# Another order for the tail of the even mixer: GLA's outputs behind the last prompt chunk's scores, two of the sample's pairs between their halves, and another place for the first output weights

## The chip, the cores and the metric

One core of one Trainium2 chip runs the kernel. The metric is the time of one execution on the device in microseconds. The median of three runs before the change is 1467.17 us (1466.62 to 1471.69).

## The reference, cut to what matters

Two layers, all in float32, on 256 prompt tokens and 64 sample tokens that have a cache of 512. Each layer is x + 0.5 FFN, a mixer, x + 0.5 FFN. The change lies in the mixer of layer 0 (`_mix_even`), which runs two kinds of heads and one output projection:

```
q, k, v, qi, ki, wi, qb, kb, vb, rb, ab = _split(h @ w_in, EVEN_SIZES)
...
o_a = _dsa_attention(q, k_all, v_all, qi, wi, ki_all, q_pos, k_pos, rel_bias,
                     min(TOPK_MAX, n_keys // 4), min(Q_BLOCK, L))
...
o_b, s_new = _gla_chunked(qb * (B_KEY_DIM ** -0.5), kb, vb, log_alpha, s0, min(CHUNK, L))
o_b = _rmsnorm(o_b.astype(h.dtype), gla_norm).reshape(bsz, L, B_VW) * jax.nn.silu(rb)
out = jnp.concatenate([o_a.reshape(bsz, L, A_W), o_b], axis=-1) @ w_out
```

Attention has 8 heads of 64 (4 pairs), softmax over selected keys with a relative bias, in blocks of 64 queries: four prompt chunks (0 to 3) and the sample (called 4), whose keys are 512 cached ones and 64 of its own. GLA (gated linear attention) has 4 heads with keys of 64 and values of 128, computed by chunks of 64: an output is a masked product inside the chunk plus a product with the state before it, then an RMS norm, a gain and silu(rb).

## The kernel before, in words

The kernel is written by hand for five engines, each with its own list of instructions; semaphores tie them together, and each engine runs its list strictly in the order written. All activations are kept transposed, features on 128 partitions and T = 320 tokens (256 prompt, 64 sample) along the free dimension. Weight products are float32 in three parts: weights and activations are each split into a high part (rounded, type fp32r) and a low part (the rest), and each block is hi*hi + hi*lo + lo*hi. ScalarE writes high parts, VectorE or POOL (GpSimd) subtracts to get low parts.

The even mixer (`even`, TensorE at L779) projects h in 26 tiles of columns, and then `gla_and_attention` (L874) runs the tail: scores of the chunks, token rows of keys and values, GLA's scores, state updates and outputs, softmax turns and values. Its order is a list of calls at the end of `gla_and_attention` on TensorE (up to `values_sample(3)`), with a matching list on ScalarE and one on VectorE. What each name means:

- `scores(b)` (L921): products of a prompt chunk's queries with its keys, for four pairs of heads, into PSUM banks 6 and 7 for chunk 3. VectorE's `logits(b)` (L2178) adds the bias and takes the row maximum, ScalarE's `exps(b)` (L1574) does the exponential and its sum, VectorE's `probs(b)` (L2212) scales. TensorE's `turn(b)` (L934) transposes the probabilities (chunk 3: banks 3 and 4), ScalarE's `turned(b)` (L1581) copies them to SBUF (`pT`), TensorE's `values(b)` (L947) multiplies by the values, VectorE's `heads_out(b)` (L2219) copies the heads to `oT`.
- the same for the sample by pair: `scores_sample` (L962, all four pairs at once, semaphore `qk_pe` once), `logits_sample(p)` (L2194), `exps_sample(p)` (L1591), `probs_sample(p)` (L2206), `turn_sample(p)` (L973), `turned_sample(p)` (L1596), `values_sample(p)` (L985).
- `gla_outputs` (L904): ten units (2 pairs of heads, 5 chunks) of two products each into PSUM columns 0 to 1279 (banks 0, 1 and half of 2). Each float32 product is two instructions. Then ScalarE's `gla_heads` (L1561) squares and sums, and does the tanh of the gate, VectorE's `gla_norm` (L2157) and ScalarE's `gla_root` (L1570, needs a table load) give the norm, VectorE's `gla_out` (L2166) scales, TensorE's `gla_turns` (L915) transposes, VectorE's `gla_gated` (L2169) multiplies by the gate and signals `ob_ready`.
- `heads_high` (ScalarE, L1602) and `heads_low` (VectorE, L2228) split the heads for the output projection; `project_out` (L683) does for each of 8 column tiles 24 products, GLA's four blocks of heads first and attention's four from the thirteenth product on. It waits for the low parts of GLA's heads (`o_lo` 1), and ahead of the thirteenth product for all (`o_lo` 3), and for the weights (`wo_lo`).
- `split_out` splits the weights of the output projection, a quarter (256 columns, 2048 numbers per partition) at a time, in two halves: the high part by ScalarE (L1475, `copy` is line L1330), the low part of the first quarter by POOL (L2625), of the others by VectorE (L1989). They alternate between two places, `ev_wo[0]` and `ev_wo[1]` (L350). SP (SyncE) loads the raw quarters into two buffers `dn`; the third load waits for the low parts of the first (`load_dn`, L496).

Memory is shared by hand. `ev_wo[0]` lay on GLA's matrices and the cached keys (`RB` from `bd_at + 1024`), and `ev_wo[1]` on the queries and turned probabilities (`RA` from 0 to 4095). `RA` 0 to 2047 holds the queries of chunks 0 to 3, `RB` 0 to 2047 parts of the projected tiles and the token rows of keys, which POOL stores to DRAM (`out_sem` counts eight stores: index keys, values, keys, GLA states). The sample's logits lie over those of chunks 2 and 3: pairs 0 and 1 on chunk 3's, pairs 2 and 3 on chunk 2's.

The order of the sample's banks is `sample_banks = (6, 7, 0, 1)`; pairs 2 and 3 use banks of GLA's outputs and wait for `ob_ready` 4.

Of the kernel before, what the change touches and what calls it, by code (L numbers as in the profile page):

```python
# [114 lines left out]
def build(nc, I, O):  # L115
    with ExitStack() as ctx:
# [227 lines left out]
        def Sg(i):  # L344
# [5 lines left out]
        ev_wo = tuple((rounded(f"ev_wo_hi{i}", at, 2048), rounded(f"ev_wo_lo{i}", at + 2048, 2048))  # L350
                      for i, at in enumerate((RB_at + bd_at + 1024, RA_at)))
# [24 lines left out]
        sample_banks = (6, 7, 0, 1)  # L376

# [208 lines left out]
        def _(pe):  # L586
# [287 lines left out]
            def gla_and_attention():  # L874
# [29 lines left out]
                def gla_outputs():  # L904
# [3 lines left out]
                    for u in range(10):  # L908
# [4 lines left out]
                    ins.then_inc(s["go_pe"], 1)  # L913
# [20 lines left out]
                def turn(b):  # L934
# [27 lines left out]
                def scores_sample():  # L962
                    pe.wait_ge(s["l_done"], 4)
                    for p in range(A_PAIRS):
                        if p == 2:
                            pe.wait_ge(s["ob_ready"], 4)
                        mm(bank(sample_banks[p]), qbd[:, 4, p, :], kcT[:, p, :], start=True, stop=True)
                    for p in range(A_PAIRS):
                        ins = mm(bank(2)[:, p * 64:(p + 1) * 64], qbd[:, 4, p, :], pr[:, T_K + p, TP:T],
                                 start=True, stop=True)  # L970
                    ins.then_inc(s["qk_pe"], 1)

                def turn_sample(p):  # L973
                    pe.wait_ge(s["p_ready"], 5 + p)
                    if p == 0:
                        pe.wait_ge(s["pt_evac"], 4)
                    elif p >= 2:
                        pe.wait_ge(s["pt_evac"], 3 + p)
                    for kt in range(5):
                        w = P if kt < 4 else TS  # L980
                        out = bank(sample_banks[p])[:, kt * P:(kt + 1) * P] if kt < 4 else bank(3 + p % 2)[0:TS, 0:P]
# [3 lines left out]
                def values_sample(p):  # L985
                    pe.wait_ge(s["pt_evac"], 5 + p)
                    if p == 0:
                        pe.wait_ge(s["pv_evac"], 4)
# [4 lines left out]
                    if p == A_PAIRS - 1:  # L993
                        ins.then_inc(s["pv_pe"], 1)
# [16 lines left out]
                gla_outputs()  # L1011
                scores(3)
                values(2)
# [3 lines left out]
                scores_sample()  # L1017
# [1767 lines left out]
```

## Time and profile before

| | |
|---|---|
| runs, median (range) | 1467.17 us (1466.62 to 1471.69) |
| profiled execution, its own time | 1470.07 us |
| its span | 1468.4 us |
| PE (TensorE) busy | 1417.3 us, 97% |
| DVE (VectorE) busy | 882.5 us, 60% |
| ACT (ScalarE) busy | 597.9 us, 41% |
| POOL busy | 368.6 us, 25% |
| mean granted clock of TensorE | 0.978 of full |

PE is TensorE's matmuls, PEld its weight loads, DVE VectorE, ACT ScalarE, POOL GpSimd. Times are microseconds from the start of the span. A float32 product is two MATMUL records. The mean duration of a matmul overlaps its neighbours, so a sequence is timed by its first start and last end, or by the chain, whose pieces don't overlap. PEclk is the granted TensorE clock: 1.00 is 2.4 GHz, 0.50 is 1.2 GHz. The tail of the even mixer is the stretch from about 373 to 439.4, the output projection that from 439.4 to 466.6; two FFNs, the odd mixer and another FFN follow.

### The profile page before, as it was taken

Reading aid. Unit: us, or ns where it says so; the run is one execution under the profiler, and the core shown is the slowest. Engines: PE = TensorE matmul, PEld = TensorE weight load, DVE = VectorE, ACT = ScalarE, POOL = GpSimd, SP = SyncE. Lnnn points to the kernel's source line nnn. Section 1 sums busy time; section 2 is a strip of 40 time slices with the busy share of each in tenths; the row PEclk is TensorE's granted clock in tenths of the full one; section 3 lists DMA queues with packets and bytes.
Section 4 is the critical chain, followed back from the end, with each engine's and each line's share of the span. In section 5 each row is a group of like instructions: output and inputs, shape, how many; then the busy total and the mean of one; then the engine's idle time right before and its main releaser. Section 6 shows DMA issues by size and latency. Waiting matters only on the chain.

```text
span 1468.4 us, 25201 instructions
## 1 busy us (share of the span) xinstructions
PE 1417.3 (97%) x9678; PEld 1384.0 (94%) x9678; DVE 882.5 (60%) x1395; ACT 597.9 (41%) x992; POOL 368.6 (25%) x344
## 2 busy tenths in 40 slices
PE   7999999999869999999999999999999989999998
PEld 7999999998859999999999999989999779999998
DVE  5666555674756666655666655667565446666542
ACT  5333324446543433333433332558433534333322
POOL 4000024765515100012000002637766232000000
PEclk9999999999979999999999999989999999999999
DMA  7655951344302555854555674222212223555751
GB/s 194 177 156 145 286 142 47 115 121 126 115 2 86 160 154 143 221 159 97 143 143 143 180 217 118 61 83 87 87 58 82 83 70 87 164 151 143 187 154 40
DMA packets 324027, 188.21 MB, mean 128 GB/s; under 512 B 10954, under 2 KB 321352, under 8 KB 323964
## 3 DMA queue, kind: packets, MB, share of 16 engines
q1 hardware_dynamic: 322080, 183.22, 45.2%
q0 software_dynamic: 1216, 3.98, 0.9%
q8 instruction: 42, 0.69, 0.2%
q10 hardware_dynamic: 668, 0.15, 0.1%
q14 instruction: 21, 0.17, 0.0%
HBM read 183.22 MB, written 4.11 MB: 128 GB/s over the span
## 4 chain that ended last, share of the span: by engine, by line
PE 90%; DVE 4%; ACT 4%; issue 1%; DMA 0%; ACTq 0%; POOL 0%; DVEq 0%
PE PS L620 21%; PE PS L621 21%; PE PS L622 21%; PE PS L725 2%; PE PS L727 2%; PE PS L726 2%; PE PS L746 2%; PE PS L748 2%; PE PS L747 2%; PE PS L1184 2%; PE PS L1167 2%; PE PS L698 1%; PE PS L699 1%; PE PS L700 1%; DVE RA L2302 1%
## 5 line engine op out<-in xcount | busy, mean ns | idle before, releaser
L620 PE MATMUL PS<-h_hi,w_parts 128*128 128x320 f32 x1408 | 437.4, 311 | 4.5 <-DVE h_lo L1895 2.5
L621 PE MATMUL PS<-h_lo,w_parts 128*128 128x320 f32 x1408 | 435.8, 310 | 0.0
L622 PE MATMUL PS<-h_hi,w_parts 128*128 128x320 f32 x1408 | 435.7, 309 | 0.0
L620 PEld LDWEIGHTS PS<-h_hi,w_parts 128*128 128x128 f32 x1408 | 265.0, 188 | 5.9 <-issue 4.4
L621 PEld LDWEIGHTS PS<-h_lo,w_parts 128*128 128x128 f32 x1408 | 265.1, 188 | 0.3
L622 PEld LDWEIGHTS PS<-h_hi,w_parts 128*128 128x128 f32 x1408 | 265.1, 188 | 0.0
L1330 ACT ACTIVATE w_parts<-gu 128x1024 fp32r<-128x1024 f32 x176 | 176.6, 1050 | 160.5 <-PE PS L622 154.9
L620 PE MATMUL PS<-act_hi,w_parts 128*128 128x320 f32 x704 | 217.7, 309 | 0.0
L622 PE MATMUL PS<-act_hi,w_parts 128*128 128x320 f32 x704 | 217.5, 309 | 0.0
L621 PE MATMUL PS<-act_lo,w_parts 128*128 128x320 f32 x704 | 217.5, 309 | 0.0
L1883 DVE TENSOR_TENSOR w_parts<-gu,w_parts 128x1024 fp32r<-128x1024 f32 x176 | 209.1, 1229 | 3.8 <-ACT w_parts L1330 3.6
L2615 POOL TENSOR_TENSOR w_mix<-gu,w_mix 128x512 fp32r<-128x512 f32 x116 | 151.9, 1321 | 110.2 <-ACT w_mix L1330 109.9
L1330 ACT ACTIVATE w_parts<-dn 128x1408 fp32r<-128x1408 f32 x64 | 84.8, 1372 | 183.5 <-PE PS L622 183.5
L621 PEld LDWEIGHTS PS<-act_lo,w_parts 128*128 128x128 f32 x704 | 132.2, 188 | 0.0
L620 PEld LDWEIGHTS PS<-act_hi,w_parts 128*128 128x128 f32 x704 | 132.2, 188 | 0.0
L622 PEld LDWEIGHTS PS<-act_hi,w_parts 128*128 128x128 f32 x704 | 132.2, 188 | 0.0
L2603 POOL TENSOR_TENSOR RB<-xT 128x320 f32<-128x320 f32 x5 | 3.6, 719 | 484.3 <-DVE xT L1927 469.6
L1441 ACT ACTIVATE rs<-rs 128x320 f32<-128x320 f32 x88 | 41.5, 472 | 203.2 <-DVE rs L1908 203.2
L1883 DVE TENSOR_TENSOR w_parts<-dn,w_parts 128x1408 fp32r<-128x1408 f32 x64 | 118.8, 1896 | 7.5 <-ACT w_parts L1330 7.4
L1914 DVE TENSOR_TENSOR rs<-rs,PS 128x320 f32<-128x320 f32 x88 | 42.9, 488 | 127.6 <-PE PS L622 127.1
L1330 ACT ACTIVATE w_mix<-gu 128x512 fp32r<-128x512 f32 x116 | 71.8, 630 | 115.4 <-PE PS L727 61.0
L1923 DVE TENSOR_TENSOR rs<-PS,RB 128x320 f32<-128x320 f32 x32 | 15.7, 491 | 137.4 <-PE PS L622 137.4
(381 smaller groups left out, 2358.9 us busy)
## 6 DMA issues: line engine op xcount, KB each, us to landing
gu<-in_ffn_w_gate SPq DMA_DIRECT2D x88, 512.0 KB, 4.0
gu<-in_ffn_w_up SPq DMA_DIRECT2D x88, 512.0 KB, 5.2
dn<-in_ffn_w_down SPq DMA_DIRECT2D x32, 1408.0 KB, 7.1
gu<-in_od_w_in SPq DMA_DIRECT2D x32, 512.0 KB, 5.0
gu<-in_ev_w_in SPq DMA_DIRECT2D x26, 512.0 KB, 4.8
dn<-in_ev_w_out SPq DMA_DIRECT2D x4, 1024.0 KB, 5.1
dn<-in_od_w_out SPq DMA_DIRECT2D x4, 1024.0 KB, 5.8
RB<-bias_rows POOLq DMA_DIRECT2D x2, 576.0 KB, 6.1
```

The lines of the kernel that those rows point to most:

```text
L620: mm(out, w_hi, hi, start=first, stop=False)
L621: mm(out, w_hi, lo, start=False, stop=False)
L622: return mm(out, w_lo, hi, start=False, stop=last)
L725: mm(out, w_hi, h_hi[:, k, :], start=(k == 0), stop=False)
L726: mm(out, w_hi, h_lo[:, k, :], start=False, stop=False)
L727: ins = mm(out, w_lo, h_hi[:, k, :], start=False, stop=(k == KT - 1))
L746: mm(out, w_hi, h_hi[:, k, :], start=(k == 0), stop=False)
L1330: return act_(out, in_, ACT.Copy, scale=scale)
L1441: act_(tanh_g[:, slot, :], gated[:, slot, :], ACT.Tanh, scale=0.5).then_inc(tanh_done, 1)
L1883: tt(w_parts[:, slot, 1, w], raw[:, slot, w], w_parts[:, slot, 0, w].bitcast(F32), ALU.subtract)\
L1914: tt(gated[:, slot, :], gated[:, slot, :], bank(2 * slot + 1, T), ALU.mult).then_inc(act_done, 1)
L2615: po.tensor_tensor(mix_parts(n, t)[:, 1, w].rearrange("p (k c) -> p k c", k=4), raw[:, 4 * half:4 * half + 4, :], mix_parts(n, t)[:, 0, w] ...
```

## The change

In the tail of the even mixer:

- TensorE: `scores(3)` goes ahead of GLA's outputs; `gla_outputs` is cut into two halves of five units, with the sample's scores of two pairs between them. These are pairs 2 and 3 (`sample_pairs = (2, 3, 0, 1)` gives the order, since the logits of pairs 2 and 3 lie on chunk 2's, which is turned by then). `scores_sample`, `turn_sample` and the rest take the place e in the order. Each pair's scores signal `qk_pe` by themselves. The last 64 keys' scores of the four go to banks 3, 4, 2 and 2. The other two pairs' scores come behind the turns of the first two.
- ScalarE: the gate's tanh is a step of its own (`gla_tanh`), ahead of chunk 2's copy; `exps(3)` and `exps_sample(0)` ahead of `gla_heads`, `exps_sample(1)` ahead of `gla_root`; the split of the first quarter of weights right behind `gla_root`, with a wait for `qk_pe` 4 beside the one for `out_sem`, and ahead of `turned(3)`. Both `heads_high` of the prompt go ahead of the last two `turned_sample`.
- VectorE: the sample's first two logits ahead of `probs(3)`; GLA's norm behind `probs(3)`; `heads_out(2)`, the first two scalings, gating and `heads_out(3)` in that order.
- `ev_wo[0]`: high part to `RA` 0, low part to `RB` 0; `ev_wo[1]` to the place that `ev_wo[0]` had.
- POOL adds the sample's penalty in the new order of pairs.

```diff
-        ev_wo = tuple((rounded(f"ev_wo_hi{i}", at, 2048), rounded(f"ev_wo_lo{i}", at + 2048, 2048))
-                      for i, at in enumerate((RB_at + bd_at + 1024, RA_at)))
+        ev_wo = tuple((rounded(f"ev_wo_hi{i}", at_hi, 2048), rounded(f"ev_wo_lo{i}", at_lo, 2048))
+                      for i, (at_hi, at_lo) in enumerate(((RA_at, RB_at), (RB_at + bd_at + 1024, RB_at + bd_at + 3072))))
...
+        sample_pairs = (2, 3, 0, 1)
+        def sample_tail(e):
+            return bank((3, 4, 2, 2)[e])[:, TS * (e // 3):TS * (e // 3 + 1)]
...
-                def gla_outputs():
+                def gla_outputs(half):
...
-                    for u in range(10):
+                    for u in range(5 * half, 5 * half + 5):
...
-                    ins.then_inc(s["go_pe"], 1)
+                    if half:
+                        ins.then_inc(s["go_pe"], 1)
...
                     if b in (2, 3):
                         pe.wait_ge(s["pt_evac"], b)
+                    if b == 3:
+                        pe.wait_ge(s["l_done"], 6)
...
+                def scores_sample(e):
+                    p = sample_pairs[e]
+                    if e < 2:
+                        pe.wait_ge(s["l_done"], 4)
+                        pe.wait_ge(s["pt_evac"], 3)
+                    else:
+                        pe.wait_ge(s["ob_ready"], 4)
+                    mm(bank(sample_banks[e]), qbd[:, 4, p, :], kcT[:, p, :], start=True, stop=True)
+                    mm(sample_tail(e), qbd[:, 4, p, :], pr[:, T_K + p, TP:T], start=True, stop=True).then_inc(s["qk_pe"], 1)
...
                 turn(2)
-                gla_outputs()
                 scores(3)
+                gla_outputs(0)
+                scores_sample(0)
+                scores_sample(1)
+                gla_outputs(1)
                 values(2)
                 turn(3)
                 gla_turns()
                 values(3)
-                scores_sample()
                 turn_sample(0)
                 turn_sample(1)
+                scores_sample(2)
+                scores_sample(3)
                 values_sample(0)
+                values_sample(1)
                 turn_sample(2)
-                values_sample(1)
                 turn_sample(3)
                 values_sample(2)
                 values_sample(3)
...
+                def gla_tanh():
                     sc.wait_ge(s["prepared"], 6)
+                    sc.wait_ge(s["su_pe"], 1)
...
                 turned(0)
                 turned(1)
+                gla_tanh()
                 turned(2)
+                exps(3)
+                exps_sample(0)
                 gla_heads()
-                exps(3)
+                exps_sample(1)
                 gla_root()
-                turned(3)
-                exps_sample(0)
-                exps_sample(1)
-                turned_sample(0)
-                exps_sample(2)
-                turned_sample(1)
-                exps_sample(3)
-                turned_sample(2)
+                sc.wait_ge(s["qk_pe"], 4)
                 sc.wait_ge(out_sem, 16 * 8)
                 split_out(DN_EV, 0, ev_wo)
+                turned(3)
+                turned_sample(0)
+                turned_sample(1)
+                exps_sample(2)
+                exps_sample(3)
                 heads_high(slice(4, 8), slice(0, T), (s["ob_ready"], 4))
+                heads_high(slice(0, 4), slice(0, TP), (s["pv_evac"], 4))
+                turned_sample(2)
                 turned_sample(3)
-                heads_high(slice(0, 4), slice(0, TP), (s["pv_evac"], 4))
                 heads_high(slice(0, 4), slice(TP, T), (s["pv_evac"], 5))
                 split_out(DN_EV, 1, ev_wo)
...
-                    if p == 0:
-                        ve.wait_ge(s["qk_pe"], 5)
-                        ve.wait_ge(s["pt_pe"], 4)
+                    p = sample_pairs[e]
+                    ve.wait_ge(s["qk_pe"], (5, 6, 8, 8)[e])
+                    ve.wait_ge(s["pt_pe"], 3 if e < 2 else 4)
...
                 logits(3)
-                heads_out(2)
-                gla_norm()
-                probs(3)
-                gla_out()
-                heads_out(3)
-                gla_gated()
                 logits_sample(0)
                 logits_sample(1)
+                probs(3)
+                gla_norm()
+                gla_out()
+                heads_out(2)
                 probs_sample(0)
+                probs_sample(1)
+                gla_gated()
+                heads_out(3)
                 logits_sample(2)
-                probs_sample(1)
                 logits_sample(3)
                 probs_sample(2)
                 probs_sample(3)
...
-            for p in range(A_PAIRS):
+            for p in sample_pairs:
                 po.tensor_tensor(biasT[:, p, :], biasT[:, p, :], penS, ALU.add).then_inc(s["prepared"], 1)
```

## Rows read from the trace of the kernel before

**Rows 1.** Windows, mixer's tail and output projection: busy us (instructions) per engine.

```profile
core 0: us, PE busy (x) PEld busy (x) DVE busy (x) ACT busy (x) POOL busy (x), PEclk, DMA share, GB/s
395.40:439.40 44.00, 31.00 (x178) 25.59 (x175) 23.69 (x43) 21.91 (x58) 12.19 (x8) 0.82 0.02 7
439.40:444.40 5.00, 5.00 (x19) 5.00 (x20) 3.57 (x4) 1.40 (x2) 0.00 (x0) 0.50 0.69 223
444.40:466.40 22.00, 22.00 (x152) 22.00 (x151) 11.58 (x12) 8.75 (x12) 11.48 (x11) 1.00 0.14 46
...
406.90:413.60 6.70, 4.54 (x22) 4.54 (x23) 3.56 (x4) 3.43 (x5) 0.00 (x0) 0.50 0.01 2
413.70:423.90 10.20, 6.10 (x30) 3.70 (x29) 5.58 (x12) 0.87 (x2) 0.00 (x0) 1.00 0.00 0
```

**Rows 2.** Chain that ended last, 400 to 439: start us, us, what.

```profile
400.10 1.73 PE PS L930 x8
401.82 3.15 PE PS L958 x16
...
411.03 2.13 PE PS L918 x10
413.16 2.11 PE PS L958 x16
...
416.19 1.94 DVE hT L2175 x4
...
418.17 1.98 PE PS L967 x4
420.15 0.85 PE PS L969 x8
...
421.88 0.75 DVE RB L2204
...
423.40 0.75 DVE RB L2204
...
428.31 2.43 PE PS L991 x10
...
432.25 1.90 ACT ev_wo_hi L1330 x2
434.14 1.16 ACT ev_o_hi L1330
435.30 0.65 ACT RA L1330 x2
...
435.99 1.57 PE PS L991 x10
437.56 1.83 issue
```

**Rows 3.** Timeline, VectorE around 395: start us, us, engine, line, operation, count.

```profile
394.92 1.74 DVE L2223 COPY hT<-PS 64x256 f32<-64x256 f32 x4
```

**Rows 4.** Groups by line, 394.5 to 439.3: busy us, mean ns | idle before.

```profile
L911 PE MATMUL PS<-RB 128*128 128x128 f32 x20 | 3.9, 275 | 0.0
...
L1593 ACT ACTIVATE RB<-RB 128x576 f32<-128x576 f32 x4 | 3.1, 771 | 9.9 <-DVE RB L2204 9.9
...
L1564 ACT ACTIVATE RB<-PS 128x128 f32<-128x128 f32 x10 | 2.6, 300 | 3.4 <-PE PS L911 3.4
...
L2209 DVE TENSOR_SCALAR RB<-RB 128x576 f32<-128x576 f32 x4 | 2.1, 520 | 0.1
...
L2166 DVE TENSOR_TENSOR RB<-PS,RB 128x1280 f32<-128x1280 f32 x1 | 1.5, 1492 | 0.0
...
L1572 ACT ACT_TABLE_LOAD x1 | 1.3, 1283 | 0.0
```

**Rows 5.** Two single lines: duration ns min/median/max, first and last start.

```profile
L2230 DVE TENSOR_TENSOR ev_o_lo<-hT,ev_o_hi x3: 414/1648/1778, 435.3 to 440.2; 128x1280 fp32r<-128x1280 f32 x1, 128x1024 fp32r<-128x1024 f32 x1, 128x256 fp32r<-128x256 f32 x1
...
L2625 POOL TENSOR_TENSOR ev_wo_lo<-dn,ev_wo_hi x2: 2346/2966/3585, 433.3 to 435.6; 128x1024 fp32r<-128x1024 f32 x2
```

**Rows 6.** DMA issues of 399 to 406: KB each, us from issue to landing.

```profile
out_s_gla<-RB POOLq DMA_DIRECT2D x1, 128.0 KB, 2.2
```

More of the change, by code:

```diff
@@ L960, in values @@
                     ins.then_inc(s["pv_pe"], 1)
-                def scores_sample():
-                    pe.wait_ge(s["l_done"], 4)
-                    for p in range(A_PAIRS):
[L965 to L971, printed above, removed]
@@ L976, in turn_sample @@
+                def turn_sample(e):
+                    p = sample_pairs[e]
+                    pe.wait_ge(s["p_ready"], 5 + e)
+                    if e == 0:
                         pe.wait_ge(s["pt_evac"], 4)
-                    elif p >= 2:
-                        pe.wait_ge(s["pt_evac"], 3 + p)
+                    elif e >= 2:
+                        pe.wait_ge(s["pt_evac"], 3 + e)
                     for kt in range(5):
                         w = P if kt < 4 else TS
-                        out = bank(sample_banks[p])[:, kt * P:(kt + 1) * P] if kt < 4 else bank(3 + p % 2)[0:TS, 0:P]
+                        out = bank(sample_banks[e])[:, kt * P:(kt + 1) * P] if kt < 4 else bank(3 + e % 2)[0:TS, 0:P]
@@ L992, in values_sample @@
                                  start=(kt == 0), stop=(kt == 4))
-                    if p == A_PAIRS - 1:
+                    if e == A_PAIRS - 1:
                         ins.then_inc(s["pv_pe"], 1)
@@ L1589, in turned, with exps_sample, turned_sample @@
                     ins.then_inc(s["pt_evac"], 1)
-                def exps_sample(p):
-                    sc.wait_ge(s["nmx"], 5 + p)
+                def exps_sample(e):
+                    p = sample_pairs[e]
+                    sc.wait_ge(s["nmx"], 5 + e)
                     act_(logit(4)[:, p, :], logit(4)[:, p, :], ACT.Exp, bias=mx[:, 4, 1, p:p + 1],
                          accum_out=mx[:, 4, 2, p:p + 1]).then_inc(s["exps_done"], 1)
-                def turned_sample(p):
-                    sc.wait_ge(s["pt_pe"], 5 + p)
+                def turned_sample(e):
+                    p = sample_pairs[e]
+                    sc.wait_ge(s["pt_pe"], 5 + e)
                     sc.wait_ge(s["pv_pe"], 4)
-                    copy(pT[:, 0:4, p * P:(p + 1) * P], bank(sample_banks[p]).rearrange("p (k q) -> p k q", k=4))
-                    copy(pT[0:TS, 4, p * P:(p + 1) * P], bank(3 + p % 2)[0:TS, 0:P]).then_inc(s["pt_evac"], 1)
+                    copy(pT[:, 0:4, p * P:(p + 1) * P], bank(sample_banks[e]).rearrange("p (k q) -> p k q", k=4))
+                    copy(pT[0:TS, 4, p * P:(p + 1) * P], bank(3 + e % 2)[0:TS, 0:P]).then_inc(s["pt_evac"], 1)
                 def heads_high(tiles, cols_, done):
@@ L2666, in _ @@
             po.wait_ge(s["prepared"], 7)
-            for p in range(A_PAIRS):
+            for p in sample_pairs:
                 po.tensor_tensor(biasT[:, p, :], biasT[:, p, :], penS, ALU.add).then_inc(s["prepared"], 1)
```

27 lines of the change are left out of this document (13 added, 14 removed).

## The prediction, made before the changed kernel was run

> **What bounds it now.** I read three views: the windows by stage, the chain that ended last, and the timeline with the groups by line.
>
> The windows say where there is room. In the 22 us of the output projection from 444.4 TensorE is busy for all 22.0 us at clock 1.00; in the 44 us before it (395.4 to 439.4, the tail of the mixer) for 31.0 of 44 at a mean clock of 0.82, and VectorE and ScalarE for 24 and 22 us: a latency chain that hops between engines, none of them full [rows 1]. A microsecond gained there is gained at the end, since TensorE's work behind it is dense. The first 5 us of the projection ran at 0.50: 19 matmuls in 5.00 us, 0.27 us each, against 152 in 22.0 us, 0.145 each, at 1.00 [rows 1].
>
> The chain names the hops [rows 2]: scores of chunk 3 (400.10), values of chunk 2 (401.82), the GLA turns (411.03), values of chunk 3 (413.16), GLA's gating on VectorE (416.19), the sample's scores (418.17), then per pair logits, exponential, turn, values, and at the end two things that aren't attention: 1.90 us of ScalarE splitting projection weights (432.25) ahead of the last pair's copy-out, and 1.83 us called "issue" at 437.56. The latter is a wait of TensorE for the low parts of those weights: POOL began them at 433.3, and the second of two took 3.59 us from 435.6, to 439.2 [rows 5]; the projection starts at 439.39. They were late because their old place held keys and GLA matrices that are in use until then.
>
> **The new order, step by step.** Times are on the clock of the profiled execution.
>
> 1. Scores of chunk 3 move ahead of GLA's outputs. They wait for the heads of chunk 1, which VectorE finishes at 394.92 + 1.74 = 396.7 [rows 3]. So 396.7 to 398.6 (1.73 in the chain, 1.9 with the first one's latency [rows 2]), 3.2 us earlier. The softmax of chunk 3 moves with them, and is then hidden.
>
> 2. GLA's outputs come in halves, with two pairs of scores inside. 40 instructions took 395.4 to 400.1 (20 of L911 at a start every 0.22 us, beside 20 of L910) [rows 4], so 2.3 us a half; four pairs of scores took 1.98 + 0.85 = 2.83 [rows 2]; with the pipeline refilled between pairs I take 1.2 a pair. First half to 400.9, two pairs to 403.3, second half to 405.6. GLA's outputs are thus complete 5.5 us later than now. That is the cost of the change.
>
> 3. Behind them: ten squares on ScalarE, mean 0.30 us and overlapping a little, ten in 2.7 with their accumulator reads [rows 4], to 408.3; one sample exponential, 0.97 (0.77 [rows 4], and 0.2 to read its sum), now ahead of the root; the table load, 1.28 [rows 4]; the root, 0.2: 410.7. VectorE's scaling of the outputs takes 1.49 [rows 4], to 412.2. Now it ends at 410.5, so it is 1.7 us later. TensorE does values of chunk 2 (3.15 [rows 2]) and the turns of chunk 3 (up to 2) meanwhile, 405.6 to 410.7 at most: covered. The tanh (1.3 us of ScalarE) is hoisted to 393, where ScalarE idles until the turns at 395.6: nothing. VectorE's two logits of the sample and the product of chunk 3 fill its gap between 402 and 408: nothing.
>
> 4. GLA's turns, 2.13 [rows 2], to 414.5; values of chunk 3, sixteen products in 2.11 now, most of it after the clock rose; at 0.50 they would be 3.4. I take 3.1, to 417.6. ScalarE meanwhile splits the first weights (1.90, to 412.6) and copies chunk 3's turns (0.65 to 0.75 for two copies [rows 2]) to 413.7; that is ahead of 414.5 by 0.8, so the split on the path becomes a split beside it. If that cover went, all 1.9 would be back.
>
> 5. Two pairs' turns, five transposes each; ten take 2.13 at low clock [rows 2], so five about 0.55 at high and 0.6 with the wait, to 418.8; pairs three and four of the scores, 1.2 each, to 421.2. The gating (1.94 [rows 2]) ends at about 416.5 and is covered by TensorE's turns. Here old and new are level: the sample's first logits start at 421.03 now. But two pairs of four are already through softmax and turns.
>
> 6. Two logits follow at the present spacing of 1.52 (421.88 to 423.40 [rows 2]), 424.3; exponential 0.97, 425.3. ScalarE then does two conversions of the heads that are moved ahead of the turned copies, 1.16 and 0.95, to 427.4 (1.16 in [rows 2]; the second has 1024 columns of its 1280). The last pair's scaling (0.52 [rows 4], after a reciprocal) and turns are done at 426.7 and wait for ScalarE: 0.7 us given away. Two copies each for the two pairs; the values start at 428.1, 2.43 for the first at low clock, 1.57 for the other [rows 2]: 432.2. Now they end at 437.56.
>
> 7. The last low part of the heads is ready 3.05 us behind the values now (437.56; the piece that starts at 440.2 takes 0.41 [rows 5]). The weights are ready long before (POOL from 411.6, two of 2.35 [rows 5], to 416.3), so TensorE starts at once: twelve products at 0.27 are 3.2, as long as the heads' wait. Second half at 435.4 against 439.39 + 3.2 = 442.6: 7.2 us earlier. As TensorE is then busy without a gap from 428.1, I expect the high clock for the second half, 1.8 instead of 2.9: 1.1 more.
>
> The queues passed: SP's load of the third weights waits for POOL's two low parts and is issued at about 416 instead of 439.21; its buffer is free then, and nothing else needs SP. POOL's queue keeps its order; only its split comes earlier. The extra semaphores (one per pair) cost below 0.1 us each.
>
> Sum: 7.2 + 1.1 = **8.3 us**. The profiled execution took 1470.07 (span 1468.4) and would take 1461.8. It is 2.9 above the median of the three runs; I take the same 8.3 from the median: **1458.9**. From 0.5% (7.3 us) on, a measurement of this kernel can tell a difference.
>
> **Two places where a rule speaks.** A stretch in which TensorE only turned, eight and ten transposes from 409.1 to 413.2, was followed by the rise from 0.50 to 1.00 at 413.6, half a microsecond into the next products [rows 1, 2]. So transposes count as work here, and I expect the clock of step 5 to be high. The Trainium skill says otherwise (TensorE: Matmul & The Clock Gate, Part 4: PE-mode transpose: transposes do not count as busy); that is rival B. The trace speaks against it, once.
>
> POOL's subtraction took 2.35 us alone and 3.59 when a VectorE subtraction with two SBUF inputs of 1.65 us ran beside it [rows 5]. In the new order POOL's two run from 411.6 to 416.3, beside VectorE's scaling of the sample's probabilities; the loser may wait for a whole instruction, up to 2.35. That is rival C. The Trainium skill (SBUF — State Buffer, Who interferes with whom) calls it an exclusive lock that whole instructions hold, and the two rows agree.
>
> **The rivals.**
> A. The forecast, 7.2 (second half still at low clock) to 10.1 (high clock from 417 on: 1.2 less in the values, 0.6 less before the second half): 1457.1 to 1460.0. Chance 0.60.
> B. The clock stays low from 411. Then values of chunk 3 end at 417.9, the turns at 420.0, the scores at 424.3, the first two pairs' values at 429.4, turns at 431.6, values at 436.7, first half at 439.9, second at 443.1 against 445.4: 2.3 saved, 1464.9. Where it rises midway, up to 6 (1461.2). For it: TensorE has a hole of some 3 us before the turns, and fell after such holes at 406.9 with 6.7 us at 0.50 [rows 1]. Chance 0.14.
> C. VectorE's scalings are caught behind POOL. Caught once each, the second ends at 417.4, gating at 419.4 instead of 416.5, and TensorE, which comes to the scores at 418.8, waits 0.6. Caught for another whole instruction (POOL's pieces are stretched too, to 3.59 as above), 2.35 to 3 are off the sum. 1459.5 to 1461.9, the middle of it above the half per cent. Chance 0.17.
> D. The front does not do what it says: GLA's chain behind the later outputs eats all of it, and only the weights' two terms stay, 1.90 + 1.83 = 3.7: 1463.5. It needs the scale to end at 417 instead of 412.2. Chance 0.05.
> E. The other side. ScalarE waits for eight stores (of keys, values and states; the new place of the low part lies on the keys) ahead of the first split, and behind that wait stand now chunk 3's copy and all of the sample's, which TensorE and then everybody waits for. The last store landed 2.2 us from issue [rows 6], at about 403.2, and ScalarE arrives at 410.7. From 411.5 on each microsecond of delay is one on the path; from 420 the kernel is slower than before: a landing of 19 us instead of 2.2, with TensorE cold in the hole, 1468 to 1476. Nothing in the trace is near it. Chance 0.04.
>
> **Numbers.** Faster by over 0.5%: A, 0.60. Within 0.5%: B, C and D, 0.36. Slower: E, 0.04. The range 1456.0 to 1464.0 holds A with 1 us of spread in the runs below it, C, D and most of B.
>
> **What would show it.** Scores of chunk 3 at 396.7; the second half of GLA's outputs ending at 405.6; GLA's scaling ending at 412.2; the sample's last two scores ending near 421; the values' last product near 432 (A) or 436 (B); no issue hole before the projection; POOL's low parts before 417 with VectorE's scalings at 0.52 each (A) or stretched (C). If the scores still end at 421 and the values at 435 or later, step 6 is wrong; if the scaling ends at 415, step 3.

## The result, and the profile after

The kernel before took 1469.30 us (median of 20 runs, 1466.36 to 1474.92), the changed one 1466.65 (20 runs, 1459.88 to 1469.40): a ratio of 0.9976, interval 0.9966 to 0.9986, so by the ratio 3.5 us faster (2.1 to 5.0); the two medians differ by 2.65. The forecast was 8.3 us (1458.9, taken from the 1467.17 of three runs), and "within half a per cent" had been given 0.36. The profiled execution took 1468.95, span 1467.2, mean clock 0.979.

To compare tails that begin at different times I measure from the start of VectorE's first head copies of chunk 1 (H) to the first residual addition of the output projection: 394.92 to 445.46 before, **50.54 us**, and 395.39 to 440.99 after, **45.60 us**. So in this pair of executions the tail gave 4.9 us, and the timed 3.5 lies near it.

The first view of the changed kernel is the windows, core 0; they are the stretches between the changes of TensorE's granted clock (us of the span: length, then busy us of PE, PEld, DVE, ACT, POOL, then the clock, DMA share, GB/s).

```profile
398.40:401.70 3.30, 3.30 (x13) 2.95 (x13) 1.59 (x2) 0.00 (x0) 2.78 (x4) 0.50 0.13 40
401.80:415.20 13.40, 10.97 (x74) 8.80 (x73) 9.41 (x17) 10.55 (x38) 1.63 (x1) 1.00 0.03 9
415.40:418.70 3.30, 3.27 (x16) 3.25 (x16) 3.27 (x3) 0.00 (x0) 3.06 (x2) 0.50 0.00 0
429.10:439.20 10.10, 9.17 (x34) 8.28 (x35) 4.35 (x6) 3.83 (x8) 0.00 (x0) 0.50 0.01 2
```

The reader is to see three spells at 0.50, and where they lie: in the scores of chunk 3 and GLA's first outputs, in the values of chunk 3, and, 10 us long, in the sample's last values and the first 14 products of the projection. Of those products I had counted on the high clock for the second half.

The second view is the chain that ended last (start us, us, what).

```profile
397.28 2.76 PE PS L937 x8
...
407.56 2.70 ACT RB L1578 x20
410.26 0.54 ACT RB L1611
411.03 1.28 ACT L1589
...
412.57 1.49 DVE RB L2187
...
415.05 1.20 DVE RB L2230
416.35 2.42 DVE RB L2230
418.81 0.37 DVE hT L2196
419.27 1.47 DVE hT L2196 x3
420.79 1.12 PE PS L978 x2
...
427.23 0.60 ACT ev_o_hi L1344
...
428.30 1.04 ACT ev_o_hi L1344
429.34 0.65 ACT RA L1344 x2
430.03 5.53 PE PS L1001 x20
435.56 0.56 PE PS L704
```

Against the chain of before [rows 2], the 1.90 us of ScalarE on the projection's weights and the 1.83 us of "issue" ahead of the projection are gone. New on it are two scalings of VectorE (L2230): the same instruction took 0.52 before [rows 4], and here 1.20 and 2.42. What ran beside them is in the single lines (duration ns min/median/max, first and last start).

```profile
L2230 DVE TENSOR_SCALAR RB<-RB x4: 519/858/2422, 415.1 to 427.5; 128x576 f32<-128x576 f32 x4
...
L2646 POOL TENSOR_TENSOR ev_wo_lo<-dn,ev_wo_hi x2: 2357/2464/2571, 413.6 to 415.9; 128x1024 fp32r<-128x1024 f32 x2
```

POOL's two subtractions run from 413.57 to 415.93 and from there to 418.46. VectorE's first scaling lasts from 415.05 to 416.25, a little past the end of POOL's first piece; the second, begun at 416.35 inside POOL's second piece, ends at 418.77, just behind it. POOL itself is hardly stretched here: 2.36 and 2.57, against 2.35 and 3.59 before [rows 5].

The third view is the timeline (start us, us, engine, line, operation, count, idle before).

```profile
414.12 1.31 PE L925 MATMUL PS<-ident,RB 128*128 128x128 f32 x10 [2.43 <-DVE RB L2187]
415.45 3.62 PE L967 MATMUL PS<-RA,RB 128*128 128x128 f32 x16
418.91 1.25 PE L991 MATMUL PS<-ident,RB 128*128 128x128 f32 x10
420.79 1.12 PE L978 MATMUL PS<-RB,RA 128*128 128x512 f32 x2 [0.62 <-DVE hT L2196]
...
430.03 5.53 PE L1001 MATMUL PS<-RA,RB 128*128 128x128 f32 x20 [1.23 <-ACT RA L1344]
...
440.99 0.49 DVE L2020 TENSOR_TENSOR xT<-PS,xT 128x320 f32<-128x320 f32 x1 [0.56 <-PE PS L706]
...
418.49 22.35 SPq L506 DMA_DIRECT2D dn<-in_ev_w_out  x2
```

TensorE stood 2.43 us ahead of the GLA turns, 1.23 ahead of the last two pairs' values, and 0.62 ahead of the third pair's scores, which wait for the gating (L2196), as the gating waits for the two scalings.

### The profile page after: what moved, and what is told of

Its sections match the earlier page's. It is cut to its first block, busy times and chain, and to the rows that moved or that the text cites. A ratio compares the mean times of both kernels' runs of the same rounds, so it can differ in the third digit from the quotient of the medians.

```text
span 1467.2 us, 25208 instructions
## 1 busy us (share of the span) xinstructions
PE 1421.7 (97%) x9678; PEld 1387.8 (95%) x9678; DVE 885.2 (60%) x1395; ACT 597.7 (41%) x992; POOL 367.5 (25%) x344
## 4 chain that ended last, share of the span: by engine, by line
PE 89%; DVE 5%; ACT 3%; issue 1%; DMA 1%; SPq 0%; POOL 0%; ACTq 0%; DVEq 0%
PE PS L626 21%; PE PS L627 21%; PE PS L628 21%; PE PS L731 2%; PE PS L732 2%; PE PS L733 2%; PE PS L752 2%; PE PS L753 2%; PE PS L754 2%; PE PS L1198 2%; PE PS L1181 2%; PE PS L704 1%; PE PS L705 1%; PE PS L706 1%; DVE RA L2323 1%
```

## The experiments

Three causes could have eaten the 4.8 us between forecast and result: the scalings behind POOL, the low clock of the end, and steps whose length I had wrong. All kernels were timed in five rounds against the kernel before on the same chip. The second column is the ratio of the timed runs. The third is from H to the first residual addition, from one profiled execution; the last is the time at 0.50 inside that stretch. A saving called timed is a difference of two medians unless the text says "by the ratio".

```
kernel               ratio (interval)         tail us   us at 0.50
before               1                        50.54     20.6
changed              0.9976 (.9966-.9986)     45.60     17.2
e1 changed, again    0.9963 (.9950-.9976)     45.58     17.2
e2 weights alone     0.9959 (.9943-.9975)     44.92     13.8
e3 order alone       0.9949 (.9929-.9969)     42.98     10.4
e4 POOL later        0.9953 (.9942-.9965)     44.16     13.9
e5 heads first       0.9940 (.9921-.9958)     39.56      0
e6 outputs first     0.9958 (.9940-.9975)     40.85      3.5
e7 e4, e5, e6, copy  0.9921 (.9903-.9939)     38.34      3.5
e8 clock kept up     0.9957 (.9940-.9974)     40.99      0
e9 before, kept up   0.9972 (.9960-.9984)     46.27      3.4
e10 e8 and e4        0.9926 (.9902-.9951)     38.51      0
e11 e7, kept up      0.9918 (.9897-.9938)     37.68      0
```

**e1, the changed kernel once more**, with nothing edited, as the measure for e2 to e4 on their chip.

> The changed kernel itself, once more, for the spread of one execution. Theory T (the gain of the tail is about 4.5 us in the profile: first block of the projection ends at 440.95 instead of 445.42, and what is lost behind it, in the untouched odd mixer, is the luck of the granted clock): the difference to the kernel before is 2 to 5 us again, and a new trace shows the first residual addition of the projection at 439 to 442 while the shift at the end of the span differs from the 1.2 us of the first trace. Rival G (the later stages give the gain back systematically): the shift at the start of the FFN is again near 4.5 and the shift at the end again near 1, lost again between 970 and 1090.

Measured: 1466.67 against 1471.86. Its tail is 45.58, with the scalings at 1.19 and 2.42 and the low spells within half a microsecond of the same places. The mechanism, the clock's spells included, repeats in this second execution. Its span is 2.3 us shorter than before's, where the first profile had 1.2.

The low spells don't repeat in every execution, though, and this limits what one profile of each kernel can say. In the first 390 us, ahead of every edit, the kernel before has low spells at 11, 362 and 373 us, the changed kernel and e1 at 12, 337 and 364, and e3 and e4 only one, at 362. H itself comes between 393.0 and 396.9. So where two kernels' spells differ, the edit is not the only possible reason.

**e2, the split weights alone.** The kernel before, with

```
+ for i, (at_hi, at_lo) in enumerate(((RA_at, RB_at), (RB_at + bd_at + 1024, RB_at + bd_at + 3072)))
  turned(3)
+ sc.wait_ge(s["qk_pe"], 4); sc.wait_ge(out_sem, 16 * 8); split_out(DN_EV, 0, ev_wo)
  ...
  turned_sample(2)
- sc.wait_ge(out_sem, 16 * 8); split_out(DN_EV, 0, ev_wo)
```

> The weights' part alone: the old order of the tail, the first weights in the new places, split by ScalarE behind the copy of chunk 3's turns. Theory T (the prediction's terms of 1.90 and 1.83 us are real, and they are what most of the measured 3.5 us consists of): 3 to 4 us faster than before, no hole before the projection, the values' last product near 435.7, the projection's first block ending near 441.7. Rival W (the weights' wait only hid the wait for the heads' low parts, which comes 1.2 us later): 1.9 to 2.5 us faster.

**e3, the new order alone.** The changed kernel with the old places of the weights and their split between the turned copies of pairs three and four:

```
+ for i, at in enumerate((RB_at + bd_at + 1024, RA_at))
- sc.wait_ge(s["qk_pe"], 4); sc.wait_ge(out_sem, 16 * 8); split_out(DN_EV, 0, ev_wo)
  turned(3)
  ...
  turned_sample(2)
+ sc.wait_ge(out_sem, 16 * 8); split_out(DN_EV, 0, ev_wo)
  turned_sample(3)
```

> The order alone: the new order of all three engines, the first weights in the old places and split where they were, between the last two copies of turned probabilities. Theory T (the order gains about 1 us net, since its gain of two pairs is eaten by the lock between POOL and VectorE, the hole before chunk 3's scores and the low clock; here POOL's subtraction does not run beside the scalings, so the lock's 2 us come back, but the 3.7 us of the weights stay on the path): 1 to 3 us faster than before, scalings at 0.52 us, and the hole before the projection again. Rival O (the order is worth the predicted 4.6 us): 4 to 5 us faster.

Measured, e2: 1465.45, 6.4 us below the kernel before on its chip (6.0 by the ratio); tail 44.92, 5.6 less than before. e3: 1462.95, 8.9 below (7.5 by the ratio); tail 42.98, 7.6 less. By their middle values either part alone gains at least what the whole change gains (e1: 5.2 timed, 5.0 in the tail), but the three intervals overlap, so the timed runs don't rank them. What they do show is that the parts don't add up: 6.0 and 7.5 by the ratio would be 13.5, and e1 has 5.4 (3.5 to 7.4). Both gained more than had been written for them. The traces offer two reasons. First, POOL. In e3 it subtracts at 426, when VectorE's scalings of pairs one and two are long over. From the timeline of e3:

```profile
412.65 0.52 DVE L2229 TENSOR_SCALAR RB<-RB 128x576 f32<-128x576 f32 x1
...
413.28 0.52 DVE L2229 TENSOR_SCALAR RB<-RB 128x576 f32<-128x576 f32 x1
413.83 1.93 DVE L2195 SCALAR_TENSOR_TENSOR hT<-PS,cols,RB 128x320 f32<-128x320 f32 x4
...
426.04 4.64 POOL L2645 TENSOR_TENSOR ev_wo_lo<-dn,ev_wo_hi 128x1024 fp32r<-128x1024 f32 x2 [27.23 <-ACT ev_wo_hi L1344]
```

In e2 POOL runs from 414.01 to 418.67, but VectorE's first scaling of the sample comes at 424.35 and takes 0.52. Only with both parts in one kernel do the two meet. Second, the clock: the table's last column falls in both, which the edits or the execution may have caused. TensorE's hole of 2.42 us ahead of the GLA turns stands in e3 as in the changed kernel, and no low spell follows it in e3.

**e4, POOL behind the scalings.** The changed kernel with one wait more on POOL, for the second scaled pair:

```
+ po.wait_ge(s["p_ready"], 6)
  split_out(DN_EV, 0, ev_wo, 0)
```

> The changed kernel with one wait more: POOL starts the low parts of the first weights only when VectorE has scaled the sample's first two pairs. Theory C (VectorE's scalings of 1.20 and 2.42 us instead of 0.52 are POOL's subtractions on the same memory path, and stand on the path through the gating): both scalings at 0.52, gating starts at about 416, the sample's last two scores 1.5 to 2 us earlier, and 1 to 2.5 us off the time of the changed kernel. Rival N (chunk 3's values, which end at 419.07, bound the step anyway): scalings at 0.52, but the scores start at 420 still and the time is the same within 0.7 us.

From its timeline:

```profile
413.10 3.61 PE L967 MATMUL PS<-RA,RB 128*128 128x128 f32 x16
...
417.71 1.02 PE L978 MATMUL PS<-RB,RA 128*128 128x512 f32 x2
...
412.69 0.52 DVE L2230 TENSOR_SCALAR RB<-RB 128x576 f32<-128x576 f32 x1
...
413.32 0.52 DVE L2230 TENSOR_SCALAR RB<-RB 128x576 f32<-128x576 f32 x1
413.87 1.93 DVE L2196 SCALAR_TENSOR_TENSOR hT<-PS,cols,RB 128x320 f32<-128x320 f32 x4
...
413.93 4.67 POOL L2646 TENSOR_TENSOR ev_wo_lo<-dn,ev_wo_hi 128x1024 fp32r<-128x1024 f32 x2 [15.08 <-DVE RB L2230]
```

Both scalings are back at 0.52, with POOL's work as long as it was and only behind them. So the stretch of the scalings is POOL's doing, and that is shown by the edit and not only by the neighbourhood. Not everything of VectorE's is held: the gating begins at 413.87, beside POOL's first piece, and takes 1.93 as before (1.94 [rows 2]), and POOL's pieces take 2.35 each. The gating starts 2.6 us sooner after H (20.8 instead of 23.4). Only 1.4 of that arrives in the tail. In the timed runs it is 3.3 beside e1 by the medians and 1.5 by the ratios, with intervals that overlap, so the timed gain of this wait alone is not shown. The tail's 1.4 has a reason in the trace: the gating is through at 415.80, and the scores stand now behind TensorE's own work, the values of chunk 3 at the low clock (3.61, to 416.7) and the turns of two pairs (to 417.7).

**e5, the heads' conversions ahead of the exponentials.** The changed kernel with

```
- exps_sample(2); exps_sample(3)
  heads_high(slice(4, 8), ...); heads_high(slice(0, 4), ...)
+ exps_sample(2); exps_sample(3)
  turned_sample(2)
```

> The changed kernel with both conversions of the prompt's heads moved ahead of the last two sample exponentials, into ScalarE's idle stretch of 2.5 us. Theory S (step 6 of the prediction: these conversions stand on the path, 2.2 us at 427.1 to 429.2, while the last pairs' turns are done): the last pairs' values start 1 to 1.5 us earlier, and the tail, from the first copy of heads to the first residual addition, is 1 to 2 us shorter than the changed kernel's 45.6. Rival: the exponentials are pushed back by as much, or the values run at low clock anyway and start of the low spell only moves: under 0.5 us.

Measured: 1460.60 against 1470.17, 9.6 us (8.8 by the ratio, 6.2 to 11.6); tail 39.56, 6.0 less than the changed kernel's where 1 to 2 had been written. The values follow the last turns at once, and no low spell lies in the tail at all:

```profile
395.10:434.60 39.50, 32.08 (x209) 26.11 (x208) 29.47 (x48) 22.38 (x58) 11.65 (x8) 1.00 0.11 34
```

Not all of this is the edit's. It changes ScalarE's order only behind the first two pairs' copies, at about 420, and the spells at 398 and 415 are gone already. Chunk 3's scores in the changed kernel and in e5:

```profile
397.28 2.76 PE L937 MATMUL PS<-RB,RA 128*128 128x256 f32 x8 [2.22 <-DVE hT L2244]
...
396.96 1.97 PE L937 MATMUL PS<-RB,RA 128*128 128x256 f32 x8 [1.17 <-DVE hT L2244]
```

TensorE came later to this wait, and the hole is 1.17 us instead of 2.22. When the gating starts, e5 is 1.7 us ahead (21.76 behind H, not 23.42). So of the 6.0 us in the tail at least 1.7 are the execution's. How much of the rest is the order and how much the clock can be estimated from e8, which has no low spell either and a tail of 40.99: 1.4 us for the conversions' place and 4.6 for the clock. That is a subtraction of single executions; e8's fillers are in it too. The chain of e5 first:

```profile
425.49 0.53 DVE RB L2230
...
426.06 0.76 PE PS L991 x5
426.83 2.90 PE PS L1001 x20
```

and of e8:

```profile
426.88 1.04 ACT ev_o_hi L1352
427.93 0.65 ACT RA L1352 x2
...
428.62 3.09 PE PS L1005 x20
```

**e6, GLA's first outputs ahead of chunk 3's scores.** The changed kernel with

```
+ gla_outputs(0)
  scores(3)
- gla_outputs(0)
  scores_sample(0)
```

> The changed kernel with the first half of GLA's outputs ahead of chunk 3's scores, so that TensorE has work while VectorE copies the heads of chunk 1. Theory H (the hole of 2.2 us ahead of chunk 3's scores, and the 3.4 us at half clock that follow it, cost GLA's chain 2 to 3.5 us): no low spell near 398, the second half of the outputs ends 2 to 3.5 us earlier against the first copy of heads than in the changed kernel (12.1 us behind it), and GLA's scaling too; the tail is 1.5 to 3 us shorter than 45.6. Rival: chunk 3's softmax, now 2.3 us later, bounds instead (its turns must be done ahead of its values): under 1 us.

Measured: 1461.99, 8.2 us (6.2 by the ratio); tail 40.85 with 3.5 us at 0.50. This is a half miss. The point was to use TensorE's time while the copies of chunk 1 finish, but GLA's scaling of its outputs starts 15.40 us behind H: earlier than the changed kernel's 17.18, but level with the 15.53 of e8, which keeps the old order. The chain says why:

```profile
395.78 1.74 PE PS L937 x8
...
397.55 1.24 DVE RB L2207
...
398.83 1.13 PE PS L978 x2
```

The sample's scores wait for VectorE's product for chunk 3's logits (L2207), which waits for chunk 3's scores. The idle time only moved from ahead of these scores to behind them. The tail is nevertheless 4.8 us shorter than the changed kernel's, and 13.7 of the 17.2 us at 0.50 are gone. e8 keeps the old order, has no low clock and comes to 40.99, so I put e6's gain to the clock; it is argued from this pair, not tried alone. Nor is the clock all the edit's doing. The longest spell, from 429.0 in the changed kernel, stood behind holes of 0.98, 0.26 and 1.23 us. e6 has the same three, in code that it leaves as it was, and no spell:

```profile
425.98 3.08 PE L1001 MATMUL PS<-RA,RB 128*128 128x128 f32 x20 [1.23 <-ACT RA L1344]
```

The same values took 5.53 us in the changed kernel. So the holes in front alone don't decide whether the clock falls.

**e8, the clock kept up.** The changed kernel with products of the identity into an unused bank wherever TensorE waited; they add work and change no result:

```
+ def filler(n):
+     for _ in range(n):
+         mm(bank(7)[:, 0:P], ident[:, :], ident[:, :], start=True, stop=True)
  turn(2)
+ filler(7)
  scores(3)
  ...
  turn(3)
+ filler(9)
  gla_turns()
  ...
  values_sample(1)
+ filler(3)
  turn_sample(2)
  turn_sample(3)
+ filler(4)
  values_sample(2)
```

> The changed kernel with TensorE kept busy in four of its waits: 7, 9, 3 and 4 products of the identity with itself into an idle bank, which nobody reads. Theory K (the waits bring the clock down to half, at 398, 415 and 429 in the profile, 17 us at 0.50 in all, and that costs the path some 5 us: 1.7 in the outputs, 1.7 in chunk 3's values, 2.5 in the last values, 1.7 in the projection's first block, less what was hidden): at most one low spell is left between 390 and 445, the last two pairs' values take 3.0 to 3.2 instead of 5.5, and the tail is 3 to 6 us shorter than 45.6. Rival: the fillers cost what they save, since each one delays what waits behind it (up to 0.4 us where one overshoots), or the clock falls all the same: within 1 us.

Measured: 1463.51 against 1470.17 (6.3 by the ratio, beside e1's 5.4, with intervals that overlap); tail 40.99, 4.6 less than the changed kernel's. The windows of e8 show the whole tail at the high clock:

```profile
395.60:436.60 41.00, 36.60 (x246) 30.52 (x245) 29.62 (x48) 21.78 (x58) 10.74 (x8) 1.00 0.10 33
```

The scalings are still 1.20 and 2.42. So the lock is not an effect of the clock, and the two losses are separate.

**e9, the same for the kernel before**: 16 fillers ahead of turn(3), 4 ahead of the sample's third scores, 15 ahead of turn_sample(0), 4 ahead of values_sample(3) and 7 behind it.

> The kernel before, with TensorE kept busy in its waits: products of the identity with itself into a bank that is idle there, 16 ahead of chunk 3's turns, 4 ahead of the sample's third pair of scores, 15 ahead of the sample's first turns, 4 ahead of the last pair's values and 7 ahead of the projection. This prices the low clock in the kernel before: its tail, from the first copy of heads to the first residual addition, is 50.5 us in the profile, with three low spells of 6.9. Theory K (the change's own gain at equal clock is what the forecast summed, 7 to 8 us, and the clock took half of it back, since the tail after had 17 us at half clock and more work under it): no low spell in the tail and 47.5 to 49.5 us, against 41.0 of the changed kernel with fillers, so 6.5 to 8.5 at equal clock. Rival M (the clock takes as much before as after, and the forecast's sum was too large): 45 to 46.5, so 4 to 5.5 at equal clock.

Measured: 1466.12 against 1470.16, 4.0 us; tail 46.27, 4.3 less than before. The windows of e9:

```profile
396.90:427.20 30.30, 27.23 (x190) 23.10 (x191) 18.16 (x35) 13.74 (x44) 5.78 (x6) 1.00 0.03 9
427.40:430.70 3.30, 3.30 (x16) 2.81 (x14) 2.40 (x7) 1.51 (x4) 0.00 (x0) 0.50 0.02 5
```

One spell of 3.4 us is left in it, so 4.3 is a little low. My theory that the low clock had hurt the changed kernel more than the one before falls: it cost both about the same, 4.3 and 4.6. At a clock kept up the change is worth up to 46.27 - 40.99 = **5.3 us** in the tail, less what e9's spell cost (at most 1.7, if its 3.4 us halve at the high clock), and as they are 4.9. The timed ratios of e8 and e9 lie 2.2 us apart with intervals that overlap, so these sizes are the traces' alone.

**e10, clock kept up and POOL behind the scalings**: the edits of e8 and e4 together.

> The changed kernel with the fillers, and POOL waiting for the first two scalings: the lock alone, at a clock that stays up. With fillers alone the tail was 41.0 and gating started 21.8 us behind the first copy of heads. Theory C: no low spell in the tail, gating at 19.1 to 19.5, the third pair's scores 1.5 to 2.5 us earlier (they were at 23.8), tail 38.5 to 39.5. Rival N (TensorE's own queue of values and turns is as late): scores at most 0.5 earlier, tail over 40.5.

Measured: 1458.70 against e9's 1466.12 on the same chip, 7.4 us; tail 38.51 against 46.27, 7.8. Against e8's tail it is **2.5 us**: the price of the lock where no clock hides it (4.6 by the two ratios, whose intervals overlap). The windows of e10:

```profile
396.80:435.30 38.50, 36.10 (x246) 30.56 (x245) 27.04 (x48) 21.67 (x58) 10.51 (x8) 1.00 0.10 35
```

VectorE's busy time is 27.04 instead of e8's 29.62, 2.6 less for the same 48 instructions: 0.68 and 1.90 from the two scalings.

**e7, four edits together**: POOL's wait of e4, the order of e5, the outputs of e6, and one that was not tried alone, chunk 3's copy ahead of the split:

```
- sc.wait_ge(s["qk_pe"], 4)
+ turned(3)
  sc.wait_ge(out_sem, 16 * 8)
  split_out(DN_EV, 0, ev_wo)
- turned(3)
```

> Four repairs together, without fillers: POOL waits for the scalings, conversions of the heads ahead of the last exponentials, first half of the outputs ahead of chunk 3's scores, chunk 3's copy ahead of the split. If their gains add up (lock 2, heads 1 to 1.5, outputs first 1.5 to 3): the tail is 40 to 42 us against 45.6, and the kernel is 8 to 11 us faster than the one before. If the clock decides (fewer holes of work, but the same waits relative to the work): 43 to 44, and 5 to 7 us faster.

Measured: **1457.79** (1456.54 to 1458.80) against 1470.17, a ratio of 0.9921 (0.9903 to 0.9939): 11.6 us by the ratio, faster than both kernels. Its tail is 38.34, below the 40 to 42 that had been written for gains that add up, with one low spell, in the GLA turns and the first values of chunk 3. The windows of e7:

```profile
410.00:413.30 3.30, 3.30 (x16) 3.30 (x17) 2.84 (x8) 1.26 (x2) 1.14 (x1) 0.50 0.00 0
```

**e11, e7 with fillers** (9, 3 and 4 at e8's last three places).

> The four repairs together with three of the fillers (ahead of GLA's turns, of the third pair's turns and of the last values). Theory K: the one low spell that the repairs left (3.5 us at 409.9) goes, the tail is 37 to 38.3 us against 38.3, and the kernel is equal to the four repairs or up to 1.5 us faster. Rival: fillers stand in the way of the work behind them and cost 0.3 to 1 us.

Measured: 1458.27 against 1470.16, ratio 0.9918 (0.9897 to 0.9938); tail 37.68. The spell is gone and 0.7 us with it, but the timed ratio is e7's within the interval. In these runs fillers bought nothing more.

## Why the prediction was wrong

The direction and the removed terms held; the size was 8.3 instead of 3.5. By the clock time of the steps, the first residual came at 440.99 instead of 437.2, 3.8 late. Of that 0.5 is the later H. The rest is in the trace, step by step: at the end of GLA's scaling the kernel was 1.4 behind the forecast, through a low spell in the scores of chunk 3 and the first outputs; GLA's turns at the high clock gave back 0.9; chunk 3's values and the two pairs' turns lost 0.4, the wait for the gating 0.6; the last values lost 1.4 to 1.5 (5.53 instead of 4.0), and the projection's first block 0.4. So three terms are mis-sized, the stretched scalings and two low spells, and the trace alone doesn't say what each is worth.

With no low spell in either tail, the change with POOL's wait is worth 7.8 (e9 against e10, with e9's one spell left in it), and 5.3 without the wait (e9 against e8). The forecast without its clock term was 7.2. So apart from the clock what is missing is about the size of the lock's 2.5. That it comes out so near is in part luck, since the forecast had some steps at the low clock. In the changed kernel as it is, low-clock values of chunk 3 hide part of the scalings, so the lock shows only 1.4 (e4) in the tail there.

**Step 5 failed, through the term that I had put into rival C.** It has the gating end at about 416.5 behind scalings of 0.52 each, and TensorE at 418.8 for the last two pairs. The scalings took 1.20 and 2.42, the gating ended at 420.74, and the scores began at 420.79. C was priced at 0.6 to 3 us with a chance of 0.17; it measured 1.4 in the kernel as it is and 2.5 without low spells, and happened in every execution profiled with this placing (after, e1, e5, e6, e8). I take it as no matter of chance: both instructions hang on the same stretch of the chain, POOL on ScalarE's split and VectorE on its own scaling of GLA's outputs. A sum that puts them side by side should have carried the stretch as its own term. I took 0.52 because that row was the only one of this operation, but it came from a stretch without POOL [rows 4]; the row for the meeting was POOL's 3.59 [rows 5], and I had it. The Trainium skill (SBUF — State Buffer, Who interferes with whom), by which whole instructions hold the lock, agrees with 416.35 to 418.77 beside POOL's piece that ends at 418.46. The side that waits is not fixed: before, it was POOL.

**The clock's terms failed too, in steps 1, 6 and 7.** Step 1 moved the scores of chunk 3 behind a wait and put nothing for the clock there: TensorE stood 2.22 us ahead of them, the clock fell at 398.3, and the scores and first outputs took 1.7 us more than written. Step 7 gave 1.1 us that did not come. It expected the high clock for the second half of the first projection block, since TensorE would be busy without a gap. The spell began at 429.0, before the values started at 430.03: behind holes of 0.98 and 0.26 us and inside one of 1.23. It lasted 10.3 us, through the values (5.53 instead of 4.0) and into the second half: the first residual at 440.99 and not near 437.2. Step 6 had put 4.0 for these values, as before the change. I had begun the account at the values, but the holes ahead of them don't settle it either: with the same holes e6 kept the high clock. For a single execution the clock of this stretch was not to be forecast from the rows I had. In the difference it weighs less, as the kernel before had paid about the same for its low clock (4.3 against 4.6); the saving of 1.1 that I had added is what is missing.

**The others, one by one.** Step 1: the scores of chunk 3 began 1.9 us behind H (predicted 1.8), but took 2.76 and not 1.9, at the low clock from 398.3. Step 2: the second half of GLA's outputs ended at 407.5, not 405.6; 0.5 of that is the later H, 0.9 the scores, 0.8 the first half of the outputs at the low clock, less 0.3 that the two pairs took under their 2.4. Step 3: the pieces came to 6.5 us where the sum had 6.6 (2.70, 0.54 instead of 0.97 for what the exponential adds behind the squares, 1.28, 0.22, 1.49, and short waits between); that the end is 414.06 and not 412.2 is step 2's delay. Its last test, a scaling that ends at 415, was not met. Step 4: GLA's turns took 1.31 at the high clock, not 2.13, and the values 3.62 in a low spell, not 3.1: together 4.9 instead of 5.2, right by two errors that cancel. They began late with step 3. Step 6: the conversions are on the path as said, ahead of the turned copies at 429.34, and e5 against e8 gives them 1.4 us where I had 0.7. The wait before the projection is gone, the low parts were ready long before (418.46), and SP's load was issued at 418.49 instead of 439.21, with no harm.

**The rivals.** B fell: the turns at 414.12 ran at the high clock, and the time at 0.50 came in separate spells, no longer in sum than before (17.2 against 20.6). Its low clock in the last values and the first block, though, is what the trace shows. The range ended at 1464.0, below B's own 1464.9, though it was said to hold most of B. Whether transposes count stays open, since each stretch of them here lies among products. D and E fell. D's saving of 3.7 is the nearest to the timed 3.5, but that is luck: the tail is 4.9 us shorter, and GLA's scale ended at 414.06, not 417; the wait for the stores showed nothing, as ScalarE began the split weights at 412.44, right behind the root of 412.32.

**What stays open** is the part behind the tail. From the first residual to the end of the span the kernels have the same code, and it took 1022.9 us in the profile of before and 1026.2 after; over the eleven experiments 1022.3 to 1025.3, with no order that follows the edits. Behind the tail before has 28.8 us at the low clock and the changed kernel 33.2, in other places. So of the 4.9 us in the tail a single pair of profiles shows only 1.2 in the span, and the timed 3.5 (2.1 to 5.0) is compatible with the 4.9. Whether the later part gives some of it back each time, through other low spells, these runs do not decide. e8 is the clearest case: 9.6 us off the tail, and 6.3 (3.8 to 8.8) by the timed ratio; e10 has 12.0 and 10.9. The profiled executions are not the middle ones either: the changed kernel's 1468.95 is the second slowest of 20, e8's 1460.67 the second fastest of 7, and e9's 1469.85 the slowest of 12.

## What to carry to other kernels

When a piece of POOL's work is moved out of a wait, look at what VectorE has at its new time, and carry the overlap as a term of its own until a row says otherwise: here a scaling of 0.52 us was held for nearly a whole POOL instruction, while the gating beside one was not held. One wait on a semaphore, which moves POOL behind two such scalings, is worth 2.5 us of the tail at the high clock and 1.4 in the kernel as it is. In a chain that hops between engines the granted clock is a term as large as the change: fillers took 4.3 and 4.6 us off two tails. But spells differ from one execution to the next, so compare stretches in which the clock agrees, as e8 and e10, and leave the rest to the timed runs. And the parts of a change do not add up when each moves work onto the other's time, so try the parts alone.

## What the runs showed of the hardware that was not expected

The lock can fall to either side. POOL's piece took 3.59 us beside VectorE's 1.65 before [rows 5], and in the changed kernel POOL's took 2.36 and 2.57, with VectorE's 0.52 stretched to 2.42.

Sixteen values products have two lengths at one clock. From the chain of e9, chunk 2 and then chunk 3, both at 1.00:

```profile
403.52 3.15 PE PS L962 x16
...
413.60 1.80 PE PS L962 x16
```

0.20 against 0.11 us for each instruction. They are not all of one shape: chunk 2 has 192 keys, so its products take 128 and 64 rows in turn, and chunk 3's all take 128. The shorter ones are thus in the slower group. Whether the change of shape is the cause was not tested.

Runs of one kernel spread with the granted clock of the whole execution: the changed kernel took from 1459.88 us (clock 0.987) to 1469.40, more than the change is worth; the five runs of 1464.3 to 1464.7 had 0.983 and the profiled 1468.95 had 0.979.
